# Sample stage and entry of a streaming encoder layer: constants made earlier, state products by 32 rows, first operations reordered

## The chip, the cores and the metric

One core of one Trainium2 chip. The metric is the device time of one execution in microseconds, the median of several runs. In the rows PE is TensorE (PEld its loading of weights), DVE VectorE, ACT ScalarE, POOL GpSimd and SP SyncE, which here issues nearly all plain DMAs. A row with SPq shows SyncE issuing a DMA, not the transfer.

## The reference, cut to what matters

The layer runs over 1024 prompt rows and over 8 sample requests of 16 rows (128 rows, one tile). Cut to what the change touches:

```
mod = silu(c) @ w_ada + b_ada                      # c: 1 prompt row and 8 sample rows, nine in all
h = rmsnorm(x, ln1) * (1 + sc1) + sh1              # sh1, sc1, ... are slices of mod
qa, ka, va, qb, fb, ib, gb = split(h @ w_in)
# (A) attention: s = q k^T / 8 - slope(head) * |distance|, softmax with a sink per head, times v
# (B) recurrence over one block:  b = cumsum(logf)
o = (q k decayed, causal) @ i + (q * exp(b)) @ S
kd = k * exp(b_last - b)
S_new = exp(b_last) * S + kd^T @ i                 # per request and head, S is 64 x 64
ob = rmsnorm(o, o_norm) * silu(g)
x = x + g1 * (concat(oa, ob) @ w_out)
```

After that come a second norm, the router and a mixture of 16 experts. The sample rows attend to a cache of 128 rows and the 16 new ones.

## The kernel before, in words

The kernel is written by hand for each engine: every engine has its own list of instructions, in order, and semaphores join them. Blocks follow one another with a barrier of all engines between them: projection, sampling, mixing, route, experts.

**projection.** The weights of the modulation, w_ada, come in 24 chunks of 128 rows and 2048 columns (load_stage, L311) through a ring of three buffers; TensorE multiplies a chunk with the nine rows of silu(c) (ada, L450). The first eight chunks give shift and scale of the first norm. Their bias (bias4, L334) is loaded into four strips of 32 partitions, ln1 (L337) as a column for each of eight chunks; both stand in SyncE's queue behind the first three chunks. mod_row (L624) adds the bias, TensorE turns the result, and VectorE makes mod_a and mod_b for the two kinds of rows, prompt and sample (L633 to L641). make_h (L643) makes the modulated h of a tile: two operations, a copy to a rounded format by ScalarE (keep_h, L532), and the rest (L659). Every product is done in three passes, high by high, high by low, low by high; split on ScalarE (L536) makes the high part of the weights and split on VectorE (L617) the low part, each in four parts of two chunks. Then come the jobs by group (i, f, q, kv, qa, g), each a row tile or a column tile, over four banks of PSUM (L481 to L505). Chunks 8 to 23 of w_ada are multiplied between the jobs of f and q.

**sampling.** One tile of 128 sample rows. TensorE's list is at L889 to L980: the diagonal, the turned cache, four levels of the decayed products, which VectorE places into a table (place, L1068), the scores, the turned probabilities, the output of the recurrence (L939 and L946), the state products (L954) and the products with the values (L964, L970). VectorE makes the distances of the attention (L1079 to L1090) between the placements. GpSimd spreads i over the requests (L856, zero outside a request's 16 rows), so that one product of 128 rows and 512 columns a head gives all eight requests' state, and decays the old state (L869); VectorE adds the two (L1127), and SyncE stores them (L834). ScalarE and VectorE split the output weights w_out into high and low part in between (L988, L1044), eight parts. SyncE loads, in this order: the new v, the gate, the attention half of w_out (L815), eight sinks (L821), the other half (L822), the state (L824), the router, and mixing's first tile.

**mixing.** Eight prompt tiles. TensorE's list per tile is at L1445 to L1504; the preamble does the turning of q and k and the diagonal of tile 0 (L1442 to L1444). fill (L1337) is the output projection of the tile before, taken apart to stand between the other products. GpSimd makes the gaps and the product of k and q for the diagonal (L1298 to L1328), VectorE begins with constants (L1645 to L1663), among them pick_e, which the router's logits use.

**route** and **experts** follow; the change touches one line of route.

## Time and profile before

| | us |
|---|---|
| median of three runs | 1271.75 (1268.3 to 1272.49) |
| the profiled execution | 1266.32 |
| its span, first to last instruction | 1264.6 |

```profile
span 1264.6 us, 21477 instructions
## 1 busy us (share of the span) xinstructions
PE 1133.5 (90%) x6953; PEld 932.0 (74%) x6954; DVE 732.4 (58%) x1029; ACT 554.3 (44%) x931; POOL 363.5 (29%) x434
...
PE   4799999999876999999998169999999999999993
DVE  0763510452278677787874765536194595856772
ACT  1663421332354555655553144414073365634650
POOL 1001100122254444443340121333332332433322
PEclk9799999999957999999999569999999999999997
DMA  9827781531187432333311663855669779797784
```

The strips cut the span into 40 slices of 31.6 us; a digit is the busy share in tenths, for PEclk the clock granted to TensorE in tenths of full speed. The sample stage lies in slices 12 and 13 (counted from 1), the route in slice 23. In a timeline row the columns are start, duration (both us), engine, line, operation, output<-inputs, shape and count, and in brackets how long the engine sat idle before it and what it waited for.

### The profile page before, as it was taken

To read this page: it belongs to the slowest core of one execution; us is meant where nothing else is said; L and a number is where in the kernel's file an instruction comes from. 1 tells how busy PE (TensorE), PEld (TensorE's weight loads), DVE (VectorE), ACT (ScalarE), POOL (GpSimd) and SP (SyncE) were. 2 spreads that over 40 slices of the span, in tenths; PEclk is the share of its full clock that TensorE was granted. 3 is DMA by queue.
4 is the path that set the end of the run, shared out by engine and by line. 5 is a ranking of instruction groups with operands and counts; after the bars stand their busy time and mean duration, and the time that the engine had idled before them with its cause. 6 is when DMAs were issued, how large, how long until landed. Compare 5 with 4: busy or idle time off the path is not lost. (4 is left out here: it accounts for less than half of the span.)

```text
span 1264.6 us, 21477 instructions
## 1 busy us (share of the span) xinstructions
PE 1133.5 (90%) x6953; PEld 932.0 (74%) x6954; DVE 732.4 (58%) x1029; ACT 554.3 (44%) x931; POOL 363.5 (29%) x434
## 2 busy tenths in 40 slices
PE   4799999999876999999998169999999999999993
PEld 1688888988664777777776157888887888878873
DVE  0763510452278677787874765536194595856772
ACT  1663421332354555655553144414073365634650
POOL 1001100122254444443340121333332332433322
PEclk9799999999957999999999569999999999999997
DMA  9827781531187432333311663855669779797784
GB/s 347 301 93 247 251 296 54 177 120 63 54 224 199 124 112 81 114 113 113 114 51 38 281 234 150 296 170 187 202 235 379 238 277 380 265 390 260 253 317 100
DMA packets 88838, 249.86 MB, mean 198 GB/s; under 512 B 17841, under 2 KB 47281, under 8 KB 75458
## 3 DMA queue, kind: packets, MB, share of 16 engines
q1 hardware_dynamic: 76674, 204.92, 44.8%
q0 software_dynamic: 12096, 44.05, 13.1%
q8 instruction: 41, 0.67, 0.2%
q14 instruction: 27, 0.22, 0.1%
HBM read 205.02 MB, written 43.93 MB: 197 GB/s over the span
## 5 line engine op out<-in xcount | busy, mean ns | idle before, releaser
L2204 PE MATMUL psum<-e_w_h,e_x_h 128*128 128x512 f32 x432 | 172.2, 399 | 9.5 <-DVE w_gu L2317 5.3
L2206 PE MATMUL psum<-e_w_h,e_x_l 128*128 128x512 f32 x432 | 170.0, 394 | 0.0
L2205 PE MATMUL psum<-w_gu,e_x_h 128*128 x432 | 169.9, 393 | 0.0
L2151 POOL DMA_INDIRECT out<-e_work,e_to x26 | 81.1, 3117 | 287.4 <-DVE e_work L2305 277.9
L2317 DVE TENSOR_TENSOR w_gu<-w_gu,e_w_h 128x1024 f32 x128 | 146.9, 1219 | 8.3 <-ACT e_w_h L2260 8.3
L2260 ACT ACTIVATE e_w_h<-w_gu 128x1024 fp32r x128 | 123.2, 1048 | 20.4 <-issue 18.8
L503 PE MATMUL psum<-p_w_h,p_h_h 128*128 128x512 f32 (+1 forms) x288 | 105.9, 368 | 3.9 <-DVE p_h_l L659 3.9
L504 PE MATMUL psum<-p_w_l,p_h_h 128*128 128x512 f32 (+1 forms) x288 | 105.2, 365 | 0.0
L505 PE MATMUL psum<-p_w_h,p_h_l 128*128 128x512 f32 (+1 forms) x288 | 105.2, 365 | 0.0
L2204 PEld LDWEIGHTS psum<-e_w_h,e_x_h 128*128 128x128 f32 x432 | 82.4, 191 | 28.1 <-DVE w_gu L2317 6.5
L2206 PEld LDWEIGHTS psum<-e_w_h,e_x_l 128*128 128x128 f32 x432 | 81.9, 190 | 17.3
L2205 PEld LDWEIGHTS psum<-w_gu,e_x_h 128*128 128x128 f32 x432 | 81.9, 190 | 16.5
L2220 PE MATMUL psum<-e_w_dh,e_u_h 128*128 x216 | 86.6, 401 | 5.7 <-issue 3.5
L2347 DVE TENSOR_TENSOR e_work<-e_work,psum 128x512 f32<-128x512 f32 x27 | 18.5, 687 | 121.7 <-ACT e_work L2289 119.7
L2289 ACT ACTIVATE e_work<-psum 128x512 f32<-128x512 f32 x27 | 16.0, 593 | 162.2 <-PE psum L2206 162.2
L2222 PE MATMUL psum<-e_w_dh,e_u_l 128*128 x216 | 84.4, 391 | 0.0
L2221 PE MATMUL psum<-w_dn,e_u_h 128*128 x216 | 84.3, 390 | 0.0
L2324 DVE TENSOR_TENSOR w_dn<-w_dn,e_w_dh x64 | 74.1, 1222 | 13.5 <-ACT e_w_dh L2270 13.5
L2270 ACT ACTIVATE e_w_dh<-w_dn x64 | 62.4, 1050 | 27.6 <-DMA w_dn<-in_w_e_down 27.6
L1420 PEld LDWEIGHTS psum<-m_q_l,m_gap 64*128 64x128 f32 x896 | 55.0, 187 | 22.0 <-issue 18.8
L1686 DVE COPY_PREDICATED m_pair<-level_mask,psum 128x512 f32<-128x512 int32 x56 | 50.2, 897 | 32.4 <-PE psum L1420 31.7
L1420 PE MATMUL psum<-m_q_l,m_gap 64*128 64x64 f32 x896 | 62.0, 277 | 5.5 <-DVE m_pair L1686 5.4
(389 smaller groups left out, 2464.3 us busy)
## 6 DMA issues: line engine op xcount, KB each, us to landing
w_gu<-in_w_e_gate SPq DMA_DIRECT2D x32, 1024.0 KB, 10.2
w_gu<-in_w_e_up SPq DMA_DIRECT2D x32, 1024.0 KB, 12.6
w_dn<-in_w_e_down SPq DMA_DIRECT2D x16, 2048.0 KB, 11.1
shared<-in_w_ada SPq DMA_DIRECT2D x24, 1024.0 KB, 6.2
p_w_raw<-in_w_in SPq DMA_DIRECT2D x5, 2048.0 KB, 9.2
tok_d<-p_tok SPq DMA_DIRECT2D x27, 256.0 KB, 2.0
feat_d<-p_work SPq DMA_DIRECT2D x12, 576.0 KB, 3.4
p_work<-in_x SPq DMA_DIRECT2D x9, 512.0 KB, 3.8
```

The lines of the kernel that those rows point to most:

```text
L503: pe.matmul(out, h_h[:, k, tile_cols(i)], wh, start=(k == 0), stop=False)
L504: pe.matmul(out, h_h[:, k, tile_cols(i)], wl, start=False, stop=False)
L505: last = pe.matmul(out, h_l[:, k, tile_cols(i)], wh, start=False, stop=(k == KC - 1))
L1420: last = pe.matmul(psum[:, M0 + h % 2, c * P:c * P + HD], gap[r, n % GAPS, c * P:(c + 1) * P], q_l[r, i % 2, c * HD:(c + 1) * HD], start=T ...
L2204: pe.matmul(psum[:, j, :], x_h[:, k, :], wh, start=(k == 0), stop=False)
L2205: pe.matmul(psum[:, j, :], x_h[:, k, :], wl, start=False, stop=False)
L2206: last = pe.matmul(psum[:, j, :], x_l[:, k, :], wh, start=False, stop=(k == KC - 1))
L2220: pe.matmul(psum[:, 5 + j, :], u_h[:, k, :], wh, start=(k == 0), stop=False)
L2221: pe.matmul(psum[:, 5 + j, :], u_h[:, k, :], wl, start=False, stop=False)
L2222: last = pe.matmul(psum[:, 5 + j, :], u_l[:, k, :], wh, start=False, stop=(k == KD - 1))
L2260: nc.scalar.activation(w_h[:, :, k, :], part(w_gu, bass.ds(e % 2, 1), k), ACT.Copy).then_inc(s["wh_ready"], 1)
L2317: dve.tensor_tensor(w.bitcast(F32R), w, w_h[:, :, k, :].bitcast(F32), ALU.subtract).then_inc(s["wl_ready"], 1)
```

## The change

- The bias of the modulation is loaded for nine rows of each strip instead of 32, into a tile that VectorE clears first; ln1 is loaded as eight rows and turned by TensorE.
- ScalarE makes the first part of the weights and then h; VectorE makes the modulation of the prompt kind, then h of tile 0, then the other splits and the sample kind.
- The distances, slopes and sinks of the sample stage are made in the projection (SyncE in the kv jobs, GpSimd in the first qa job, VectorE behind the second), in the part of the chunk ring that is free by then. The score operation multiplies them by the slope itself.
- The state products take the rows of two requests at a time (32 rows). kd is written twice, once with the rows of the odd requests zero and once with those of the even ones, so that each product gives one request. GpSimd's spreading of i is gone, and VectorE decays the state.
- SyncE loads the state ahead of w_out and stores the new state by halves of the requests, eight DMAs instead of four.
- ScalarE's and VectorE's parts of w_out are spread differently in the sample stage; VectorE's state sums come ahead of the norm, o_a ahead of the last two parts.
- Mixing: q and k copied first, the scores ahead of the diagonal of tile 0, the product ahead of the second gap, pick_e later. Two table loads of ScalarE are gone, and one for Silu stands at the end of route.

```diff
 def sample_constants(b):
+    at = b["shared"][:, 4 * D + TOK:6 * D]
+    return at[:, 0:KS], at[:, KS:KS + NKV], at[:, KS + 2:KS + 6].bitcast(I32), at[:, KS + 6:KS + 7], at[:, KS + 7:KS + 8]

 # projection, SyncE
+            sp.wait_ge(s["bias_clear"], 1)
             for j in range(4):
-                sp.dma_start(bias4[32 * j:32 * j + 32, :, :],
-                             b_ada.rearrange("(s j n) -> j s n", s=SB, n=512)[j].partition_broadcast(32)).then_inc(s["bias_loaded"], 16)
-                sp.dma_start(ln1_t[:, :], ln1.rearrange("(k p) -> p k", p=P)).then_inc(s["ln_loaded"], 16)
+                sp.dma_start(bias4[32 * j:32 * j + NT, :, :],
+                             b_ada.rearrange("(s j n) -> j s n", s=SB, n=512)[j].partition_broadcast(NT)).then_inc(s["bias_loaded"], 16)
+            sp.dma_start(ln1_rows, ln1.rearrange("(k p) -> k p", p=P)).then_inc(s["ln_loaded"], 16)
...
+                if name == "kv" and i < 8:
+                    par, j = i // G, i % G
+                        sp.dma_start(sink[par * HD + j * L:par * HD + (j + 1) * L, :], ...).then_inc(b["sink_in"], 16)
 # projection, GpSimd
+                    if i == 0:
+                        pool.wait_ge(s["chunk_used"], SB * KC)
+                        pool.iota(rows_i[:, 0:1], ...); pool.iota(dist, ...)
 # projection, TensorE, behind chunk 3
                     turn_x(0)
+                    pe.wait_ge(s["ln_loaded"], 16)
+                    pe.transpose(psum[:, J0, 0:KC], ln1_rows, ident[0:KC, 0:KC]).then_inc(s["ln_turned"], 1)
 # projection, ScalarE
-            for part in range(4):
+            split(0, 0)
+            keep_h(0)
+            for part in range(1, 4):
                 split(0, part)
-            keep_h(0)
 # projection, VectorE
+            dve.memset(bias4[:, :, :], 0.0).then_inc(s["bias_clear"], 1)
...
+            dve.wait_ge(s["ln_turned"], 1)
+            link(dve.tensor_copy(ln1_t[:, :], psum[:, J0, 0:KC]))
...
-                    dve.wait_ge(s["mod_ready"], 2)
+                    dve.wait_ge(s["mod_ready"], kd + 1)
                 if t == 0:
                     split(0, 0)
-                    split(0, 1)
+            modulation(0, slice(0, 1))
             make_h(0)
-            split(0, 2)
-            split(0, 3)
+            for part in range(1, 4):
+                split(0, part)
+            modulation(1, slice(1, NT))
...
+                    if name == "qa" and i == 1:
+                        sample_distances()
 # sampling, SyncE
+            for c in range(4):
+                sp.dma_start(state[:, c, :, :], ...).then_inc(s["state_loaded"], 16)
             for kv in range(NKV):
                 sp.dma_start(w_raw[kv * HD:(kv + 1) * HD, 0:G, :], ...
-                        sp.dma_start(sink[r, :], ...).then_inc(s["sink_loaded"], 16)
             sp.dma_start(w_raw[:, G:KC, :], ...
-            for c in range(4):
-                sp.dma_start(state[:, c, :, :], ...).then_inc(s["state_loaded"], 16)
...
+            for half in range(2):
+                sp.wait_ge(s["state_ready"], half + 1)
+                n = slice(half * 4, half * 4 + 4)
+                for c in range(4):
+                    sp.dma_start(s_sample[n, 2 * c:2 * c + 2]..., new_state[:, c, n, :]).then_inc(s["stored"], 16)
 # sampling, GpSimd
+            link(pool.tensor_tensor(half_of[:, :, :], row_of[:, 0, :, :], row_of[:, 1, :, :], ALU.add))
+            pool.tensor_tensor(row_par[:, :], half_of[:, 0, :], half_of[:, 1, :], ALU.add).then_inc(s["par_made"], 1)
-            for h in range(8):
-                ins = pool.tensor_tensor(i_m[:, h, :, :], bc(i_b[:, h * HD:(h + 1) * HD], 1, NB), bc(row_of[:, :], 2, HD), ALU.mult)
-            for c in range(4):
-                ins = pool.tensor_tensor(new_state[:, c, :, :], state[:, c, :, :], last_bc(...), ALU.mult)
 # sampling, TensorE
-            for h in range(8):
-                last = pe.matmul(psum[(h % 2) * HD:(h % 2 + 1) * HD, M0 + h // 2, :], kd_tok[:, h * HD:(h + 1) * HD],
-                                 i_m[:, h, :, :].rearrange("p n v -> p (n v)"), start=True, stop=True)
+            for odd in range(2):
+                for c in range(4):
+                    for two in range(4):
+                        for h in range(2):
+                            r, hd = slice(two * 2 * L, (two + 1) * 2 * L), slice((2 * c + h) * HD, (2 * c + h + 1) * HD)
+                            last = pe.matmul(psum[h * HD:(h + 1) * HD, M0 + two, (2 * c + odd) * HD:(2 * c + odd + 1) * HD],
+                                             kd_tok[r, odd, hd], i_b[r, hd], start=True, stop=True)
 # sampling, ScalarE
-            nc.scalar.preload_act_table_set(LN_EXP)
-            act.wait_ge(s["w_attn_loaded"], 2 * 16)
-            split(range(G))
             act.wait_ge(s["top_ready"], 2)
...
-            a(kd_tok[:, :], psum[:, OUT_B, :], ACT.Copy).then_inc(s["kdt_ready"], 1)
+            a(kd_tok[:, 0, :], psum[:, OUT_B, :], ACT.Copy, scale=row_par[:, 0:1])
+            a(kd_tok[:, 1, :], psum[:, OUT_B, :], ACT.Copy, scale=row_par[:, 1:2]).then_inc(s["kdt_ready"], 1)
+            act.wait_ge(s["w_attn_loaded"], 2 * 16)
+            split(range(3))
             act.wait_ge(s["pc_turned"], 1)
...
+            split((3,))
             act.wait_ge(s["w_out_loaded"], 16)
-            split((4, 5))
+            split((4,))
             act.wait_ge(s["ob_mm"], 2)
...
 # sampling, VectorE
-                    ins = dve.tensor_tensor(score[...], src[:, a], bc(penalty[:, kv, :], 1, 2), ALU.add)
+                    ins = dve.scalar_tensor_tensor(out=score[...], in0=bc(dist, 1, 2), scalar=-slope(kv * G) / slope(0),
+                                                   in1=src[:, a], op0=ALU.mult, op1=ALU.add)
...
             place(2)
+            dve.wait_ge(s["state_loaded"], 4 * 16)
+            dve.wait_ge(s["qe_ready"], 1)
+            decay_state(0)
             place(3)
...
+            decay_state(1)
-            split(range(6))
+            split(range(5))
             dve.wait_ge(s["osq_ready"], 1)
             dve.tensor_reduce(o_ss[:, :], o_sq[:, :, :], AX_X, ALU.add).then_inc(s["oss_ready"], 1)
-            split((6,))
+            split((5,))
+            dve.wait_ge(s["dve_decayed"], 2)
+            dve.wait_ge(s["state_mm"], 2)
+            for half in range(2):
+                dve.tensor_tensor(sums, sums, psum[...], ALU.add).then_inc(s["state_ready"], 1)
             dve.wait_ge(s["o_rs"], 2)
...
-            for half in range(2):
-                dve.wait_ge(s["state_mm"], half + 1)
-                dve.tensor_tensor(new, new, psum[...], ALU.add).then_inc(s["state_ready"], 1)
-            split((7,))
             dve.wait_ge(s["pv_mm"], 1)
             dve.tensor_tensor(o_a[:, :, :, :], ...).then_inc(s["oa_ready"], 1)
+            split((6, 7))
 # mixing, GpSimd, tile 0
                 make_gap(t, 0)
-                make_gap(t, 1)
                 pool.tensor_tensor(prod[:, :], fts(t, KB), fts(t, QB), ALU.mult).then_inc(s["prod_ready"], 1)
+                if t == 0:
+                    make_gap(0, 1)
 # mixing, TensorE
             turn_qk(0)
-            for c in range(4):
-                diagonal(0, c)
             for t in range(TP):
                 scores(t, 0)
+                if t == 0:
+                    for c in range(4):
+                        diagonal(0, c)
 # mixing, ScalarE
-            nc.scalar.preload_act_table_set(LN_EXP)
+            keep_qk(0)
             high(0, 0)
+            gap_exp(0, 0)
             high(0, 1)
-            gap_exp(0, 0)
             gap_exp(0, 1)
-            keep_qk(0)
 # mixing, VectorE
-            link(dve.tensor_copy(pick_e[:, :], ident[:, 0:NE]))
-            for j in range(1, 4):
-                link(dve.tensor_tensor(pick_e[:, :], pick_e[:, :], ident[:, j * WR:j * WR + NE], ALU.add))
...
                 rest(t + 1, 0)
+                if t == 0:
+                    link(dve.tensor_copy(pick_e[:, :], ident[:, 0:NE]))
+                    for j in range(1, 4):
+                        link(dve.tensor_tensor(pick_e[:, :], pick_e[:, :], ident[:, j * WR:j * WR + NE], ALU.add))
                 residual(t)
 # route, ScalarE, behind its last copy
+            nc.scalar.preload_act_table(ACT.Silu)
```

## Rows read from the trace of the kernel before

**Rows 1.** Windows: from:to length, busy (count) PE, PEld, DVE, ACT, POOL; clock, DMA share, GB/s.

```profile
42.28:343.00 300.72, 300.71 (x1624) 256.72 (x1624) 113.66 (x146) 112.54 (x208) 38.27 (x38) 0.99 0.46 161
351.30:395.55 44.25, 30.96 (x409) 25.33 (x409) 35.20 (x59) 22.27 (x47) 23.18 (x24) 0.62 0.88 221
...
404.75:690.00 285.25, 273.59 (x2464) 220.93 (x2463) 213.58 (x406) 151.70 (x360) 116.58 (x157) 1.00 0.32 101
```

**Rows 2.** DMA rate from 0 to 45 us, in 40 slices of 1.125 us.

```profile
GB/s 0 33 222 404 408 371 437 386 437 451 260 277 219 187 240 408 422 430 415 422 408 437 430 401 430 386 395 386 380 395 388 239 283 334 286 308 384 402 373 402
```

**Rows 3.** Timeline of TensorE at the entry: chunks 3 and 7, jobs 0 and 1.

```profile
19.37 1.93 PE L453 MATMUL psum<-shared,p_c_t 128*32 128x512 f32 x8 [4.53 <-DMA shared<-in_w_ada]
...
29.31 1.94 PE L453 MATMUL psum<-shared,p_c_t 128*32 128x512 f32 x8 [1.41 <-DMA shared<-in_w_ada]
...
42.28 0.80 PE L503 MATMUL psum<-p_w_h,p_h_h 128*128 128x512 f32 x1 [3.92 <-DVE p_h_l L659]
...
50.55 0.48 PE L503 MATMUL psum<-p_w_h,p_h_h 128*128 128x512 f32 x1
```

**Rows 4.** Timeline of all engines from 33 to 42.2 us.

```profile
34.01 0.22 DVE L641 TENSOR_TENSOR p_mod_a<-p_mod_a,p_ln_t 128x64 f32<-128x64 f32 x1
...
35.05 1.22 DVE L652 TENSOR_TENSOR p_work<-psum,p_mod_a 128x1024 f32<-128x1024 f32 x1
36.13 3.90 ACT L543 ACTIVATE p_w_h<-p_w_raw 128x1024 fp32r<-128x1024 f32 x4 [2.65 <-DMA p_w_raw<-in_w_in]
...
41.01 1.23 DVE L659 TENSOR_TENSOR p_h_l<-p_work,p_h_h 128x1024 fp32r<-128x1024 f32 x1 [1.16 <-ACT p_h_h L534]
```

**Rows 5.** Timeline of all engines from 364 to 392 us, the sample stage.

```profile
364.01 1.97 PE L884 MATMUL psum<-s_q_l,s_gap 64*128 64x64 f32 x16
364.31 1.38 DVE L1090 TENSOR_SCALAR s_penalty<-s_dist 128x144 f32<-128x144 f32 x2
366.04 3.90 ACT L988 ACTIVATE w_oh<-w_out_raw 128x1024 fp32r<-128x1024 f32 x4 [5.23 <-DMA w_out_raw<-in_w_out]
369.06 1.29 DVE L1075 COPY_PREDICATED s_pair<-level_mask,psum 128x256 f32<-128x256 int32 x2
...
370.49 1.97 PE L884 MATMUL psum<-s_q_l,s_gap 64*128 64x64 f32 x16 [4.51 <-DVE s_pair L1075]
...
376.98 1.02 ACT L1019 ACTIVATE s_pc_t<-psum 128x1024 f32<-128x1024 f32 x1 [2.84 <-PE psum L932]
...
378.91 1.48 PE L946 MATMUL psum<-s_state,s_q_m 64*32 64x64 f32 x128
...
380.32 3.65 PE L954 MATMUL psum<-s_i_m,s_kd_tok 128*64 128x512 f32 x16
...
386.92 2.35 DVE L1127 TENSOR_TENSOR shared<-shared,psum 128x1024 f32<-128x1024 f32 x2
```

**Rows 6.** Timeline of SyncE in the sample stage.

```profile
358.20 14.52 SPq L824 DMA_DIRECT2D s_state<-in_state_in  x4
...
388.16 2.99 SPq L834 DMA_DIRECT2D out<-shared  x4
```

**Rows 7.** Waits of SyncE from 343 to 404 us: total, times, longest.

```profile
SPq L748 <- DMA out<-shared: 3.2, 1, 3.2
```

**Rows 8.** Timeline of all engines from 395 to 440 us, the start of mixing.

```profile
395.55 1.28 ACT L1526 ACT_TABLE_LOAD   x1 [2.56 <-PEq L109]
397.14 2.36 DVE L1653 TENSOR_TENSOR m_pick_e<-m_pick_e,ident 128x16 f32<-128x16 f32 x3
398.20 1.27 POOL L1306 TENSOR_TENSOR m_prod<-feat 128x512 f32<-128x512 f32 x1
...
399.53 1.86 PE L1438 MATMUL psum<-m_head_cols,m_prod 128*128 128x2 f32 x8 [2.64 <-POOL m_prod L1306]
403.33 0.80 PE L1346 MATMUL psum<-w_oh,m_lhs_h 128*128 128x512 f32 x1
...
432.86 1.22 DVE L1721 TENSOR_TENSOR m_x<-psum,shared 128x1024 f32<-128x1024 f32 x1 [1.41 <-PE psum L1352]
```

More of the change, by code:

```diff
@@ L50 @@
 WIN = 128
+KS = WIN + L
 NE = 16
@@ L760, in sampling @@
         state = sb("state", [P, 4, NB, HD])
[L761 to L766 removed]
+        dist, sink = sample_constants(b)[0:2]
         eps = sb("eps", [P, 1])
```

134 lines of the change are left out of this document (58 added, 76 removed).

## The prediction

> **What bounds the kernel now.** I read the table of stages first [rows 1]. Between 42.28 and 343 us TensorE is busy 300.71 of 300.72 us, and in the mixing stage from 404.75 us on 273.59 of 285.25. In these two the order of the other engines' work costs next to nothing, and whatever starts TensorE earlier moves the end by as much. The sample stage (351.3 to 395.55) is different: VectorE is busy 35.20 of 44.25 us, TensorE 30.96 at a granted clock of 0.62, and the DMA engines 0.88 of the time. There a chain through several engines sets the end. The change works ahead of the first TensorE stretch, in the sample stage and in the first operations of mixing, so I read timelines at these three places: TensorE's for the entry [rows 3], all engines' for the rest [rows 4, 5, 8], and SyncE's queue with its own waits [rows 6, 7]. The sum is made against the profiled execution, 1266.32 us for a span of 1264.6. The median of the runs is 1271.75, 5.4 above it; I take the difference over unchanged.
>
> **The entry: from the last modulation chunk to the first projection job.** Eight chunks of w_ada (1 MB each, a ring of three buffers) feed TensorE, which waits for the DMA 4.53 us before chunk 3 and 1.41 us before chunk 7 [rows 3]. The DMA rates are in slices of 1.125 us [rows 2]: about 410 GB/s, but 260, 277, 219, 187 and 240 in the slices from 11.25 to 16.9 us. Those five slices move 1.33 MB, which at 410 takes 3.2 us; 2.4 us go to small packets. What stands in the queue there is the bias (four DMAs of 32 rows, 6 KB a row, 0.79 MB) and ln1, 1024 single elements. Nine rows are 0.22 MB, which saves 1.4 us, and ln1 becomes eight rows of 512 B. Together 3.8 us at chunk 3. At chunk 7 I count on less: the ring allows the last two loads only when TensorE is done with chunks 3 and 4, which at 1.93 us a chunk [rows 3] now come closer together than the loads behind them. I take 2.9 us (bounds 2.0 and 3.8).
>
> New here are a clearing of the bias tile on VectorE, which SyncE awaits. Behind that wait stand the bias, ln1 and chunks 3 to 7. VectorE does it as its first operation, while SyncE still issues four or five loads, so it is over in time: cost 0, and were it not, each us late is a us at chunk 3. TensorE's turning of ln1 is a single transpose of eight rows behind chunk 3; one more wait on a load that stands ahead of chunk 4 in the same queue: 0.1 us, taken as 0.
>
> After chunk 7 (call its start T, 29.31) the first job starts at T + 12.97 (42.28). In between: modulation for both kinds (the second kind 0.8 us, from 34.23 to 35.05), h in two operations of 1.2, ScalarE's four weight copies from 36.13 to 40.03, its copy of h, and VectorE's rest of h from 41.01 to 42.24 [rows 4]. Now one weight copy comes ahead of h: the weights land at T + 6.8, the copy ends at T + 7.8, h's copy at T + 8.9; VectorE has its one split done at T + 9.1 if the order of the copies is followed, and the rest of h at T + 10.3. The first job starts 2.6 us sooner. Not all of it stays. VectorE then does three splits (3.6) and the second kind of modulation (0.8) before the next tile's h, so that tile is ready about T + 19.6, while the first job and the next turning end at T + 18.6. The second job started at 50.55, T + 21.24 [rows 3]; now at T + 19.6, so 1.65 us stay. From there on TensorE is as full as before. The entry gains 2.9 + 1.65 = **4.5 us** (bounds 3.4 and 5.6).
>
> **Constants in the projection.** Eight sink DMAs move from the sample stage's queue to SyncE's kv jobs, one a job, ahead of that job's store; the two iotas go to GpSimd and nine small VectorE operations behind a qa job. TensorE has four banks there and VectorE is busy 113.66 of 300.72 us [rows 1], so I cost them at nothing. If the cover failed, the price would be their length, 4 to 5 us once, in one job.
>
> **The sample stage.** (a) The penalty ends at 365.69 [rows 5], 1.6 us after TensorE's scores are done (its next level starts at 364.01). With the distances ready and the slope inside the score operation, VectorE starts its scores 1.55 us sooner, and the pair placement at 369.06, for which TensorE waits 4.51 us, moves by the same. (b) ScalarE's four weight copies (366.04 to 369.94, held by their DMA) no longer stand ahead of the exponentials: 2.2 us sooner there. (c) ScalarE then pays a second kd copy (0.6) and three weight copies before the probabilities are copied, so that copy (376.98 now) gains only 1.0. (d) The state products: sixteen passes of 512 columns, 3.65 us, become 64 products of 32 rows, 64 wide. The products next to them on TensorE have the same shape turned round (64 rows, 32 wide) and take 1.48 us for 128 passes [rows 5]. I take 1.5: 2.15 us gained. TensorE is through with them at 380.2 instead of 383.97. (e) VectorE, which also decays the state now (2.4 us in two pieces, GpSimd's share gone; one piece stands ahead of the last placement, which the output products need, and waits for the state's load, which is now issued at 352 instead of 358.20 [rows 6] and so is in time), has by my order its state sums from 383.2 to 385.5 instead of 386.92 to 389.27, ahead of the norm. (f) The stage ends with the stores: SyncE issues them from 388.16 to 391.15 [rows 6] and waits 3.2 us more [rows 7], to 394.35. From the first issue to the end are 6.2 us, and eight half stores move the same bytes. The first can go at 384.4; the two loads of mixing's first tile are still ahead of it in the queue, so I start it at 385. The end is then 391.2, **3.1 us** sooner. The other end, o_a with its turning and copies, no longer waits for the state sums and a split and comes about as much sooner, and VectorE's two last splits end at 390. Bounds: 0 (if something else holds the stage) and 3.8.
>
> Here the Trainium skill speaks against the change: "TensorEngine Tiling (Array Packing)", section "Performance Considerations", gives each matmul an overhead of about 60 cycles however small it is. 128 passes would then be an estimated 3.2 us at 2.4 GHz, the gain of (d) 0.45 instead of 2.15, and the time some 1.5 us longer. The trace does not agree with it for tiles that lie side by side: 128 passes in 1.48 us are 11.6 ns each.
>
> **Mixing's first operations.** TensorE waits 2.64 us for GpSimd's product, then does the diagonal (1.86), the scores (2.0) and starts its first weight product at 403.33 [rows 8]. Now the scores fill that wait: q and k are copied by ScalarE first, without the table load (1.28) ahead. The product is made behind one gap pair instead of two; it started at 398.20, 2.65 after the stage's start, and comes about 1.2 sooner. Turning, copies, scores and diagonal then end at about 402.0: **1.3 us**, and VectorE's preamble, shorter by pick_e (2.36 and a copy), lets the first probabilities come in time, 0.1 more. pick_e now stands before the first residual, where VectorE waits 1.41 us for TensorE [rows 8]. Alone, without GpSimd beside it, I expect it to fit; at its old length it would push the next tile by up to 1.2. I take 1.4 (bounds 0 and 2). The other table loads (one removed, Silu's moved to the route) lie in ScalarE's idle time: 0.
>
> **Sum.** 4.5 + 3.1 + 1.4 = 9.0 us. The profiled execution would be 1257.3, the median 1262.7; I say 1262.5.
>
> **Rivals.**
> 1. *The transfers hold the ends.* Chunk 7 doesn't move because its load waits for TensorE, and the stores don't start sooner since the queue is still full. For it: the DMA share of 0.88 [rows 1]. Against it: rates of half the full one at the entry [rows 2] and the stores' late first issue [rows 6]. What stays is 1.65, 0.5 and 1.4: 1268.2.
> 2. *The weights of the output projection come late.* The state's 1 MB in short runs is now ahead of them; its four issues took 14.52 us [rows 6], and the weight copies now stand ahead of the probabilities' copy on ScalarE, and behind that the state products, sums and stores. They are needed at about 373; they landed at 366.04 [rows 5]. The state alone shifts them by 5 us, to 371. If the queue took the full 14.52, they land at 380.5, the stage loses 4 instead of gaining 3: 1269.8. Against it: those issues stood behind 4 MB of weights. Half way: 1266.
> 3. *Slower: the 32-row products don't lie side by side.* TensorE's levels, 128 wide, take 1.97 us for 16 passes, 0.123 each [rows 5]; 128 of these are 15.8 us, 14.3 more than I count, and everything behind them in the stage moves: 1277. It decides from 0.08 us a pass, where the 9.0 us are used up. For it: four row groups and two column groups read and write at once, a form not in this trace. Against it: the 128 neighbours at 11.6 ns.
>
> **Chances.** Forecast 0.70 (own range 1259 to 1266), rival 1 0.12, rival 2 0.12, rival 3 0.05, the rest 0.01. A difference of 0.3%, 3.8 us, is about what can be told from none: below 1267.9 lie the forecast, three quarters of rival 2 and half of rival 1, 0.85; within it 0.10; slower 0.05. The range of 8 in 10: 1257.5 to 1268.5, by the bounds of the three parts (3.4 + 0 + 0 and 5.6 + 3.8 + 2) cut where rival 1 begins.
>
> **What would show it.** Right: chunk 7 at 26 to 27 us, the first job near 36.7 and the second near 46; the state products at 1.5 us, the first store near 3.7 us sooner relative to the stage's start; the first weight product of mixing 6.5 us after its start; the expert stage as long as before. Wrong: a stall of more than 1.5 us between the first two jobs, ScalarE waiting for its weights ahead of the probabilities' copy, the stage still ending with the stores at its old length, or a pause of TensorE at the second tile of mixing.

## The result and the profile after

| | before | after |
|---|---|---|
| median of 20 runs each, us | 1272.34 | 1267.32 |
| lowest and highest | 1265.58, 1276.34 | 1262.37, 1271.81 |
| ratio, with its 95% interval | | 0.9964 (0.9949 to 0.9978) |
| profiled execution, and its span | 1266.32, 1264.6 | 1267.36, 1265.6 |

The kernel became 0.36% faster, some 4.6 us (5.0 by the medians), where I had forecast 9.0. The two profiled executions alone would say the opposite, since the one after is 1 us longer. The experts stage behind the change decides that: from TensorE's first product there to the end it took 523.3 us in the profile of before and 529.9 after, and between 524 and 533 in the others below. So gains are read at landmarks in front of it. The experts' first product, of the kernel before and after:

```profile
741.27 1.97 PE L2189 MATMUL psum<-ident,e_work 128*128 128x128 f32 x8 [8.11 <-DMA e_work<-h_d,e_from]
```

```profile
735.71 1.97 PE L2212 MATMUL psum<-ident,e_work 128*128 128x128 f32 x8 [7.97 <-DMA e_work<-h_d,e_from]
```

5.56 us ahead there. The rows of after that answer to [rows 3]: chunk 3, chunk 7, the first two jobs. TensorE's timeline:

```profile
18.36 1.93 PE L472 MATMUL psum<-shared,p_c_t 128*32 128x512 f32 x8 [2.85 <-DMA shared<-in_w_ada]
28.36 1.06 PE L472 MATMUL psum<-shared,p_c_t 128*32 128x512 f32 x8 [1.46 <-DMA shared<-in_w_ada]
38.61 0.79 PE L524 MATMUL psum<-p_w_h,p_h_h 128*128 128x512 f32 x1 [3.36 <-DVE p_h_l L683]
47.58 0.50 PE L524 MATMUL psum<-p_w_h,p_h_h 128*128 128x512 f32 x1 [0.36 <-DVE p_h_l L683]
```

Chunk 3 came 1.0 us sooner (19.37 before) instead of 3.8, chunk 7 0.95 (29.31) instead of 2.9, the first job 3.67 and the second 2.97. The DMA rates after, for [rows 2], in slices of 1.125 us from 0 to 45:

```profile
GB/s 0 33 222 433 401 401 422 401 430 444 270 186 123 328 422 415 430 415 393 299 408 401 211 444 390 402 406 400 386 386 237 113 341 330 266 382 400 373 402 404
```

The hole between 11.25 and 16.9 us is four slices long (270, 186, 123, 328) where it was five, though the bias now has 0.22 MB instead of 0.79. The sample stage after, for [rows 5]: TensorE, then VectorE's state sums and SyncE's stores.

```profile
373.25 1.73 PE L963 MATMUL psum<-s_state,s_q_m 64*32 64x64 f32 x128
375.11 1.18 PE L974 MATMUL psum<-shared,s_kd_tok 32*64 32x64 f32 x88
380.62 0.90 PE L974 MATMUL psum<-shared,s_kd_tok 32*64 32x64 f32 x40 [4.33 <-issue]
381.45 1.98 PE L984 MATMUL psum<-shared,s_pc_t 128*64 128x64 f32 x32
...
381.65 2.35 DVE L1138 TENSOR_TENSOR shared<-shared,psum 128x1024 f32<-128x1024 f32 x2 [1.61 <-PE psum L974]
...
382.90 4.46 SPq L866 DMA_DIRECT2D out<-shared  x8
```

In the midst of the state products, at a place with no wait in TensorE's list, it stops for 4.33 us ("issue": it waits for nothing that the profile shows). The products themselves are as cheap as I took them: 88 passes in 1.18 us, 13.4 ns each. Behind the stop the clock is the lower one: the first value products take 1.98 us, before 1.10. The stage, from TensorE's first product in it (348.42) to its first in mixing (390.33), is 41.91 us; before 44.26. Mixing after, for [rows 8]: first product, first weight product, the last slow one, the second placement level.

```profile
390.33 1.30 PE L1453 MATMUL psum<-ident,tok 128*128 128x128 f32 x5 [2.91 <-PEq L110]
396.62 0.77 PE L1367 MATMUL psum<-w_oh,m_lhs_h 128*128 128x512 f32 x1
...
400.60 0.63 PE L1367 MATMUL psum<-w_oh,m_lhs_h 128*128 128x512 f32 x1
...
401.70 1.11 PE L1441 MATMUL psum<-m_q_l,m_gap 64*128 64x64 f32 x16
```

The first weight product stands 6.29 us behind mixing's first product (before 403.33 - 395.59 = 7.74), as forecast. But eleven weight products run slower than the 0.40 us of the higher clock, instead of three (the granted clock is 0.50 from 390.4 to 400.6 us), and the second level stands at 11.37, before at 406.92 - 395.59 = 11.33: nothing is left of it there.

### The profile page after: what moved, and what is told of

Read it like the earlier page. It is cut to its first block and busy times, and to the rows that moved or that the text cites. A ratio compares the mean times of both kernels' runs of the same rounds, so it can differ in the third digit from the quotient of the medians.

```text
span 1265.6 us, 21695 instructions
## 1 busy us (share of the span) xinstructions
PE 1136.6 (90%) x7066; PEld 937.6 (74%) x7067; DVE 728.5 (58%) x1031; ACT 553.0 (44%) x930; POOL 352.7 (28%) x424
## 5 line engine op out<-in xcount | busy, mean ns | idle before, releaser
L2174 POOL DMA_INDIRECT out<-e_work,e_to x26 | 84.5, 3249 | 288.9 <-DVE e_work L2328 288.9
L2340 DVE TENSOR_TENSOR w_gu<-w_gu,e_w_h 128x1024 f32 x128 | 147.0, 1219 | 10.3 <-ACT e_w_h L2283 10.3
L2283 ACT ACTIVATE e_w_h<-w_gu 128x1024 fp32r x128 | 123.3, 1048 | 21.1 <-issue 16.4
## 6 DMA issues: line engine op xcount, KB each, us to landing
w_gu<-in_w_e_up SPq DMA_DIRECT2D x32, 1024.0 KB, 13.4
```

The lines of the kernel that those rows point to most:

```text
L2283: nc.scalar.activation(w_h[:, :, k, :], part(w_gu, bass.ds(e % 2, 1), k), ACT.Copy).then_inc(s["wh_ready"], 1)
L2340: dve.tensor_tensor(w.bitcast(F32R), w, w_h[:, :, k, :].bitcast(F32), ALU.subtract).then_inc(s["wl_ready"], 1)
```

## The experiments

Fifteen kernels ran, each derived from the kernel after, except one. Landmarks come from one profiled execution each; where a part is unedited, several of them show how far it moves by itself.

### The stop of TensorE in the sample stage

**Moved.**
```diff
             level(2)
+            for _ in range(20):
+                pe.transpose(psum[:, OUT_B, 0:P], ident[:, :], ident[:, :])
             level(3)
```

> Twenty transposes into a bank that nobody reads are put ahead of TensorE's third placement level in the sample stage, where it waits 2.95 us anyway; the rest is the changed kernel. In the changed kernel TensorE stops for 4.33 us behind the 88th of the 128 passes of the state products, at a place with no wait in its list. Theory 1, supply: the engine ran out of instructions, since 216 passes in 3.0 us (each a load and a product) use them faster than they come in past full DMA queues; what counts is the number of instructions. The stop then comes 20 passes earlier: behind about 68 passes of the state products, and lasts about as long (4 to 5 us). Theory 2, data: these passes themselves wait (for a copy, a bank, the products before). The stop stays behind 88 passes.

**With fewer bytes in the queue.**
```diff
             sp.wait_ge(s["zeros_made"], 1)
+            sp.wait_ge(s["state_mm"], 2)
             for half in (slice(0, D // 2), slice(D // 2, D)):
```

> SyncE issues the four stores of zeros and mixing's first two loads (2.9 MB in all) only when the state products are through; the rest is the changed kernel. Mixing's loads then come late, so only the stretch up to the state sums is to be read. Theory 1, supply: instructions come through the same DMA engines as the loads; without 2.9 MB in the queue the stop of 4.33 us in the state products falls under 2 us, and the state sums start 1.6 us sooner in the stage. Theory 1b, supply at a fixed price: the stop stays at 4 to 5 us, whatever the queues hold. Theory 2, data: it stays too, and a shift of the instructions (the run beside this one) doesn't move it, which tells 2 from 1b.

**With half as many state products.**
```diff
-                             kd_tok[r, odd, hd], i_b[r, hd], start=True, stop=True)
+                             kd_tok[r, hd], i_two[r, :, hd], start=True, stop=True)
...
+            pool.tensor_tensor(i_two[:, :, :], bc(i_b, 1, 2), bc(row_par[:, :], 2, QW), ALU.mult).then_inc(s["par_made"], 1)
```

> The rows are masked in i (GpSimd, two copies, early) instead of in kd, so that one product of 32 rows and 128 columns gives two requests: 32 state products instead of 64, 64 passes instead of 128, and one copy less on ScalarE. Theory 1, supply: the limit is reached at the same number of passes, so the stop now falls 24 passes into the products with the values, where the state sums don't wait for it: the state products end about 375.5, the sums start at about 380 at the latest instead of 381.65, by VectorE's own order, and the sample stage is 1 to 1.6 us shorter. Theory 2, data: no stop is left anywhere, since the passes that waited are gone, or it stays in the state products. If theory 1 holds and the stop is gone altogether, the supply had caught up by then; the stage is then 2 us shorter, TensorE's clock stays up, and mixing's first weight products run at 0.40 us instead of 0.63.

TensorE's timeline in the three kernels, in this order:

```profile
377.43 0.94 PE L976 MATMUL psum<-shared,s_kd_tok 32*64 32x64 f32 x68 [1.02 <-ACT s_cache_t L1043]
382.42 1.25 PE L976 MATMUL psum<-shared,s_kd_tok 32*64 32x64 f32 x60 [4.05 <-issue]
```

```profile
376.51 1.18 PE L975 MATMUL psum<-shared,s_kd_tok 32*64 32x64 f32 x88
379.42 1.00 PE L975 MATMUL psum<-shared,s_kd_tok 32*64 32x64 f32 x40 [1.73 <-issue]
```

```profile
376.12 1.21 PE L977 MATMUL psum<-s_i_two,s_kd_tok 32*64 32x128 f32 x64
377.26 0.92 PE L987 MATMUL psum<-shared,s_pc_t 128*64 128x64 f32 x24
383.13 0.69 PE L987 MATMUL psum<-shared,s_pc_t 128*64 128x64 f32 x8 [4.96 <-issue]
```

Twenty passes more ahead, and the stop falls behind 68 passes instead of 88; 64 passes fewer, and it falls 24 passes into the value products, as counted. So it goes by the number of instructions, not by what they work on. With 2.9 MB held back it is 1.73 us long, at the same place, and the sums start 31.5 us after the stage's start instead of 33.2. From 374 to 381 us the DMA engines are busy 0.02 of the time there, in the kernel after all of it. So what is late is something that comes through the DMA engines: 2.6 of the 4.33 us go with the load on them, 1.73 are left without it. The trace shows one transfer of the kind "instruction" (0.02 MB; the page counts 42 of this queue with 0.69 MB, 16.4 KB each) in the stretch from 378 to 379 us of the kernel after, shortly ahead of the restart, and none from 374 to 378:

```profile
q8 instruction: 1, 0.02, 7.5%
```

In the kernel with nearly idle engines such a transfer lies between 376 and 377 us, ahead of its stop, which begins at 377.69. The profile names no wait; that TensorE waits for this transfer is inferred from the count, the load and the time of the transfer together.

By the Trainium skill, "Runtime: NRT & Kernel Launch", section "Instruction fetch mechanics", instructions come in blocks of 16 KiB, 256 of them, over a DMA queue that the sequencer drives, and crossing a block is mostly hidden. The runs agree with the blocks' size, but here the crossing is not hidden: 3.4 to 5.1 us with full queues, 1.73 with nearly idle DMA engines.

The halved products shortened the stage to 389.75 - 349.78 = 39.97 us. A stop is still there, so that expectation's last sentence, on a clock that stays up, was not put to the test. The next kernel has no stop, and ten of mixing's first weight products run slower than 0.40 us there too.

**The state products of the kernel before.**
```diff
-                             kd_tok[r, odd, hd], i_b[r, hd], start=True, stop=True)
+            for h in range(8):
+                last = pe.matmul(psum[(h % 2) * HD:(h % 2 + 1) * HD, M0 + h // 2, :], kd_tok[:, h * HD:(h + 1) * HD],
+                                 i_m[:, h, :, :].rearrange("p n v -> p (n v)"), start=True, stop=True)
```

> The state products are again eight products of 128 rows and 512 columns (16 passes, 3.65 us), with i spread over the requests by GpSimd, which has nothing else to do then; order, decay, stores and the rest as in the changed kernel. Theory 1, supply: slow passes give the instructions time to come, so no stop of more than 1 us is left in state and value products; the state sums start about 31.6 us after the stage's start, by VectorE's own order, instead of 33.2, and the stage is 40.2 to 41 us long instead of 41.9: the 32-row form itself gained nothing, the other edits of the stage all of it. Theory 2: the 32-row form is worth the 2.15 us of my sum in spite of the stop; the stage is then 43 us or longer.

```profile
374.73 1.49 PE L969 MATMUL psum<-s_state,s_q_m 64*32 64x64 f32 x128
376.14 3.65 PE L977 MATMUL psum<-s_i_m,s_kd_tok 128*64 128x512 f32 x16
379.63 1.10 PE L987 MATMUL psum<-shared,s_pc_t 128*64 128x64 f32 x32
...
380.37 2.35 DVE L1139 TENSOR_TENSOR shared<-shared,psum 128x1024 f32<-128x1024 f32 x2
```

No stop, and the value products at the higher clock. The sums start 30.9 us after the stage's start instead of 33.2, without a wait, and the stage takes 389.12 - 349.49 = 39.63 us, 2.3 less than with the 32-row products (mean of nine kernels 41.91; 39.61 in the last kernel below, which has the old products too). The form that I counted as a gain of 2.15 us costs 2.3; the stage's other edits gain 4.6. And without a stop in front of the sums the form gains nothing either: with the halved products, which take 1.21 us instead of 3.65, the sums start 30.9 us after the stage's start as well, by VectorE's own order.

### The loads of the entry

**How wide the bias is, and ln1.** The bias for 32 and for sixteen rows, and ln1 as a column:
```diff
-                sp.dma_start(bias4[32 * j:32 * j + NT, :, :], ...partition_broadcast(NT))
+                sp.dma_start(bias4[32 * j:32 * j + 32, :, :], ...partition_broadcast(32))
```

> The bias is loaded for 32 rows of each strip again; ln1 by rows and the rest as in the changed kernel. Chunk 3 started at 19.37 us before and at 18.36 after. Theory 1, rows per engine: the nine rows (108 packets under 8 KB) took from 11.4 to 14.2 us in the slices of the trace, the 32 rows (384 such packets) from 11.4 to 15.0, so the nine rows gave only 0.8 us and all 32 cost chunk 3 no more than that: it starts at 18.9 to 19.3. Theory 2, bytes: 0.57 MB more at 410 GB/s are 1.4 us, so chunk 3 starts at 19.7 or later, and the ln1 rows had cost rather than gained.

```diff
+                sp.dma_start(bias4[32 * j:32 * j + 16, :, :], ...partition_broadcast(16))
```

> The bias is loaded for sixteen rows of each strip, the rest as in the changed kernel. With nine rows chunk 3 started at 18.32 to 18.62 us in four profiles of the same entry, and chunk 7 at 28.36 once and at 29.70 to 29.75 three times, 3.6 us behind chunk 6, with the DMA rate down to 146 to 262 GB/s in the two slices around 25 us; with 32 rows chunk 7 stood at 28.87 and no slice there was under 371. Theory 1, uneven: nine rows load only some of the DMA engines, and these stay behind until the eighth chunk. Sixteen rows then have no low slice around 25 us, chunk 7 follows chunk 6 by 2.5 to 2.8 us and starts at 27.5 to 28.9. Theory 2, bytes: sixteen rows are 0.17 MB more than nine, so chunk 3 starts 0.4 us later, about 18.9, and chunk 7 too, at 29.5 or later.

```diff
-            sp.dma_start(ln1_rows, ln1.rearrange("(k p) -> k p", p=P))
+                sp.dma_start(ln1_t[:, :], ln1.rearrange("(k p) -> p k", p=P))
```

> ln1 is loaded as a column of single elements again, without TensorE's turning; the bias with nine rows and the rest as in the changed kernel. Theory 1: the 1024 elements took one slice of 1.1 us of the queue (about 1000 packets under 512 B between 15 and 16 us of the trace of the kernel before), so chunk 3 starts at 19.2 to 19.8 us instead of 18.3 to 18.6, and that is all of what the entry's loads gained. Theory 2: the elements run beside other packets and cost 0.3 us or less: chunk 3 at 18.3 to 18.9.

**What is read.** Nine rows of 6 KB, each from a different place; the kernel leaves out the true bias:
```diff
-                             b_ada.rearrange("(s j n) -> j s n", s=SB, n=512)[j].partition_broadcast(NT))
+                             w_ada[NT * j:NT * j + NT, 0:SB * 512].rearrange("p (s n) -> p s n", n=512))
```

> The four bias loads keep their shape (nine rows of three pieces of 2 KB each), but every row is read from another place of the weights instead of the same place nine times; the modulation is therefore computed with other numbers in place of the bias. Chunk 3 started at 18.3 to 18.6 us with nine rows, 19.05 with sixteen, 18.67 with 32 and 14.89 with four rows and nothing repeated. Theory 1, repeated reading: transfers that read one place many times are slow whatever their rows; chunk 3 then starts at 15 to 16.5. Theory 2, shape or number of the loads: chunk 3 stays at 18.2 to 18.7.

The loads did not keep their pieces. The packets from 10 to 16 us of the kernel after, then of this one:

```profile
DMA packets 350, 1.65 MB, mean 275 GB/s; under 512 B 60, under 2 KB 68, under 8 KB 176
```

```profile
DMA packets 279, 1.66 MB, mean 277 GB/s; under 512 B 60, under 2 KB 68, under 8 KB 104
```

Of 2 KB and more, but under 8 KB, there are 108 packets in the first and 36 in the second: here each row came as one piece of 6 KB.

**Four rows instead of four times nine.**
```diff
-            for j in range(4): sp.dma_start(bias4[32 * j:32 * j + NT, :, :], ...)
+            sp.dma_start(bias_rows, b_ada[0:SW].rearrange("(j n) -> j n", n=512))
...
+                if i == 6:
+                    for j in range(4):
+                        pe.matmul(psum[32 * j:32 * j + 32, ADA, :], sel[:, j, :], bias_rows, start=False, stop=False, ...)
```

> For the first modulation only its own part of the bias is loaded ahead of chunk 3, as four rows of 2 KB, and TensorE spreads it over the nine rows by a product with a selection matrix ahead of chunk 6, where it waits for the DMA; the rest of the bias is loaded behind the second group of weights. If the low slices from 11 to 15 us come from the loading of the bias, whatever its rows, they are gone: about 2 us at chunk 3, which starts at 15.8 to 16.6, chunk 7 at 25.8 to 27 and the first job at 36 to 37.3, if the weights come sooner too. If they come from something else (the ring, the start of the queue), chunk 3 stays at 18.3 or later. If the weights of the first job, which landed at 35.1 us in the changed kernel, don't come sooner, the first job stays at 38.6.

**The same four rows by four loads; and nine rows with only the piece that is needed first.**
```diff
-            sp.dma_start(bias_rows, b_ada[0:SW].rearrange("(j n) -> j n", n=512))
+            for j in range(4):
+                sp.dma_start(bias_rows[j:j + 1, :], b_ada[j * 512:(j + 1) * 512].unsqueeze(0))
```

> As the kernel with the first bias as four rows spread by TensorE, but the four rows of 2 KB come by four loads instead of one, as many loads as the nine-row bias has. With one load chunk 3 stood at 14.89 us, with four loads of nine rows and three pieces each at 18.3 to 18.6. Theory 1, number of loads: chunk 3 at 17.5 or later. Theory 2, what the loads carry (108 pieces against 4): chunk 3 stays at 14.8 to 15.3.

```diff
-                sp.dma_start(bias4[32 * j:32 * j + NT, :, :], ...[j].partition_broadcast(NT))
+                sp.dma_start(bias4[32 * j:32 * j + NT, 0, :], ...[j, 0].partition_broadcast(NT))
...
             load_w(1)
+                sp.dma_start(bias4[32 * j:32 * j + NT, 1:SB, :], ...[j, 1:SB].partition_broadcast(NT))
```

> The bias by nine rows as in the changed kernel, but ahead of chunk 3 only the first modulation's piece of each row (4 loads, 36 pieces of 2 KB instead of 108); the other two pieces behind the second group of weights. Theory 1, number of loads: chunk 3 stays at 18.2 to 18.7. Theory 2, pieces, at a price for each: a third of the 3.5 us between 14.9 and 18.4 is left, so chunk 3 at 15.8 to 16.4, and the first job 1.5 to 2.5 us sooner than in the changed kernel's profiles (38.6 to 40.5).

| kernel | pieces of the bias ahead of chunk 3 (2 KB where not said) | chunk 3 | chunk 7 | first job |
|---|---|---|---|---|
| before, two profiles | 384, ln1 as a column | 19.37, 19.23 | 29.31, 29.30 | 42.28, 42.21 |
| after, and five others with this entry | 108 | 18.31 to 18.62 | 28.36 to 29.75, mean 29.25 | 38.61 to 40.52, mean 39.62 |
| 32 rows | 384 | 18.67 | 28.87 | 39.13 |
| sixteen rows | 192 | 19.05 | 29.94 | 40.18 |
| nine rows, ln1 as a column | 108 | 18.58 | 29.59 | 39.83 |
| nine rows from different places | 36 of 6 KB | 18.28 | 29.24 | 39.56 |
| nine rows, first piece only | 36 | 15.79 | 26.65 | 36.95 |
| four rows, four loads | 4 | 14.97 | 26.41 | 36.74 |
| four rows, one load | 4 | 14.89 | 27.00 | 37.35 |

Between nine and 32 rows chunk 3 moves by 0.7 us at most. ln1's form moves it by 0.3 at most with nine rows, and by 0.6 to 0.7 between the kernel before and the one with 32 rows. Against the last row's 14.89, the bias by rows of 6 KB costs 3.4 to 4.2 us at any width, and with the first 2 KB of each row 0.9. The number of pieces does not set this price: 36 pieces of 2 KB cost 0.9, 36 of 6 KB 3.4, and 108 of 2 KB 3.4 to 3.7. The number of loads is ruled out, and repeated reading isn't needed for the price. With sixteen rows chunk 3 and chunk 7 came where that expectation had them by the bytes (18.9, 29.5 or later), but with 32 rows chunk 3 came sooner than either of its theories had it, against the bytes. The two low slices around 25 us don't come from few engines: with sixteen rows (269, 226) they are as they were with nine. The DMA rates of the kernels with 32 rows, with nine rows' first piece, and with four rows in one load:

```profile
GB/s 0 33 211 444 393 422 430 415 437 437 209 279 229 248 400 415 422 415 422 430 408 422 371 415 386 411 402 397 384 393 331 96 382 280 253 380 386 386 386 421
```

```profile
GB/s 0 33 182 408 437 437 401 422 437 422 332 335 437 386 437 401 437 437 386 408 233 430 368 406 406 402 386 382 198 147 384 302 353 390 390 382 331 184 284 368
```

```profile
GB/s 0 33 182 466 371 437 430 415 444 415 426 422 401 400 386 313 422 320 393 335 262 371 390 393 402 402 391 388 367 350 306 239 355 386 386 382 280 195 308 422
```

The four slices from 11.25 to 15.75 us read 209 to 279, then 332 to 437, then 400 to 426. Why 36 rows of 6 KB hold the queue about as long as 128 stays open; the length of a row is what moved it.

### Mixing, and how far a profile repeats

The mixing stage of the kernel before, on the rest of the kernel after; and the kernel before once more:
```diff
             turn_qk(0)
+            for c in range(4):
+                diagonal(0, c)
             for t in range(TP):
                 scores(t, 0)
-                if t == 0:
-                    for c in range(4):
-                        diagonal(0, c)
```

> The whole mixing stage as in the kernel before, the rest as changed. Before, the first weight product came 7.74 us after the stage's first product and the second placement level 11.3 to 11.6 after; changed, 6.30 and 10.8 to 11.7: the 1.44 us are gone at the second level, as the first weight products run at 0.63 us (the lower clock) for longer. Theory 1: the clock gives the gain back; the second level stands at 11.2 to 11.7 here too, so the reordering is worth 0 to 0.4 us. Theory 2: the stop in the sample stage leaves the clock low into mixing whatever its order, and the reordering is worth 1.4 by itself: the second level here at 12.5 or later.

> The kernel before once more, unchanged, to see how far the landmarks move from one execution to the next. If its first profile was typical: chunk 3 at 19.4 us, chunk 7 at 29.3, the first job at 42.3, the sample stage 44.2 us long without a stop of TensorE in the state products, and mixing's second placement level 11.4 us after mixing's start.

Of the kernel with the old mixing: its first product, first weight product, a later one, the second level:

```profile
390.31 1.30 PE L1451 MATMUL psum<-ident,tok 128*128 128x128 f32 x5 [2.91 <-PEq L110]
...
398.05 0.79 PE L1365 MATMUL psum<-w_oh,m_lhs_h 128*128 128x512 f32 x1
...
401.19 0.41 PE L1368 MATMUL psum<-w_ol,m_lhs_h 128*128 128x512 f32 x1
...
402.46 1.11 PE L1439 MATMUL psum<-m_q_l,m_gap 64*128 64x64 f32 x16
```

Its second level stands at 12.15 us, between what the two theories expected; with the new order it stood at 10.71 to 11.69 in thirteen kernels (mean 11.24, the one with mixing's loads held back left out). The weight products turned fast at 401.2, 10.9 us after the stage's start, in the kernel after at 401.0, 10.7 after. So the clock rises at about the same time in either order, and what the new order does earlier it does at the lower clock. It seems to be worth 0.9 us beside the old order in this kernel, but only 0.2 against the kernel before (11.33 and, in the second profile, 11.60), where the clock rose sooner. One run of the old order does not settle it. The kernel before repeats well: its sample stage took 44.26 us both times, its entry differed by 0.1.

### Joined

Masked i with 32 state products, the first bias as four rows, and the norms' three repeated loads behind the second group of weights:
```diff
             load_w(1)
+            sp.dma_start(o_norm_w[:, :], o_norm.partition_broadcast(P))
+            for n, src in enumerate((q_norm, k_norm)):
+                sp.dma_start(norm_w[:, n, :], src.partition_broadcast(P))
```

> Three edits on the changed kernel: the masked i with 32 state products, the first bias as four rows spread by TensorE, and the three other loads that repeat one row (the norms' weights) issued behind the second group of weights. With the bias as four rows alone chunk 3 stood at 14.9 us, but chunks 6 and 7 followed only at 23.9 and 27.0, beside those loads. If they held them up: chunk 7 at 25 to 26.3, the first job at 35 to 36.5, the sample stage's start at 345 to 347 (before 351.3 and 351.7), its length 39.5 to 40.5 us (before 44.26), and the time 9 to 11 us under the kernel before, a ratio of 0.991 to 0.993. If the chunks are held by the ring alone: chunk 7 at 27, the first job at 37.3, the start at 347.2, and a ratio of 0.993 to 0.995.

> The joined kernel with the state products of the kernel before (eight products of 128 rows and 512 columns, i spread by GpSimd) instead of the 32 products of 32 rows. Alone this gave a sample stage of 39.63 us without a stop of TensorE, the 32 products 39.97 and, joined, 40.33. Theory: the entry as in the joined kernel (first job 36.0, the stage's start at 345.8), the stage 39.6, no stop; the time 0.4 to 1 us under the joined kernel's, which this comparison can't tell from none: a ratio of 0.988 to 0.993 to the kernel before. Rival: without the stop the loads and the products meet otherwise, the stage takes 41 us or more and the ratio is 0.993 or above.

TensorE in the joined kernel: chunk 3, the first job, the stage's first product, the stop, mixing's first product.

```profile
14.88 1.07 PE L475 MATMUL psum<-shared,p_c_t 128*32 128x512 f32 x8 [0.98 <-DMA shared<-in_w_ada]
...
36.03 0.79 PE L532 MATMUL psum<-p_w_h,p_h_h 128*128 128x512 f32 x1 [2.76 <-DVE p_h_l L693]
...
345.84 2.08 PE L924 MATMUL psum<-shared 64*128 64x128 f32 x16 [8.36 <-PEq L110]
...
378.52 1.11 PE L998 MATMUL psum<-shared,s_pc_t 128*64 128x64 f32 x17 [4.31 <-issue]
...
386.17 1.30 PE L1465 MATMUL psum<-ident,tok 128*128 128x128 f32 x5 [2.73 <-PEq L110]
```

It took 1260.63 us (median of 4 runs, the kernel before beside it 1272.24 of 7): a ratio of 0.9908 (0.9881 to 0.9936), below the interval of the kernel after. With the old state products it took 1263.34 (5 runs, before 1271.9 of 8), a ratio of 0.9930 (0.9904 to 0.9955): no stop, a stage of 39.61 us, but its entry came out later in the profile (first job 37.82, stage start 347.63), which that edit doesn't touch. The two intervals overlap, so which form is better is not decided; both beat the kernel after by their medians, the first by its interval too. That the three repeated loads held up chunks 6 and 7 isn't shown either: in this last kernel they stood at 24.71 and 27.19 without them.

## Why the prediction was wrong

| step | forecast | measured |
|---|---|---|
| entry, the loads (chunk 7) | 2.9 | 0.05 (29.30 to a mean of 29.25) |
| entry, the order of splits and h | 1.65 | 2.0 |
| sample stage | 3.1 | 2.4 (44.26 to a mean of 41.91 in nine kernels) |
| mixing, to the second level | 1.4 | 0.2 (11.47 to a mean of 11.24) |
| sum | 9.0 | 4.6 |

The measured means are of the kernels above in which that part is unedited; the order's 2.0 is the stage's start, 351.52 to a mean of 349.47 in six kernels, less the 0.05. Their sum is the 4.6 us of the ratio.

- **The loads: the mis-sized term, 2.85 us of the 4.4 that are missing.** I priced the hole in the DMA rates [rows 2] as 1.4 us for the bytes of the rows left out and 2.4 for small packets ("Nine rows are 0.22 MB, which saves 1.4 us, and ln1 becomes eight rows of 512 B. Together 3.8 us at chunk 3"). Chunk 3 came only 0.85 us sooner (19.30 to a mean of 18.45); by the kernels above ln1's form is worth 0.7 of it at most and the rows 0.2 (18.67 with 32). The place was right, for without the 36-row bias chunk 3 does come 4.4 us sooner than before. But the price hangs on the length of a row, 6 KB, which the change kept, and hardly on the number of rows. The ring took what was left, at the place where I expected it to take 0.9: SyncE issues chunk 7's load only behind TensorE's work on chunk 4, at 23.94 and 24.29 us before and at 23.05 to 24.52 (mean 23.88) after. The profile of the kernel after alone would have flattered the step: its chunk 7 is the earliest of six. The estimate by the Trainium skill, "DMA: Bandwidth & Descriptors", section "Why a DMA increments its semaphore by 16 and not by 1", 0.4 us less for nine rows on nine engines, can't be told from these runs: by it sixteen rows on sixteen engines take as long as nine on nine, and chunk 3 stood at 19.05 us there.
- **The order in the entry.** The first job stands at T + 10.25 (forecast 10.3), the second at T + 19.22 (19.6), with a stall of 0.36 us between them (1.0 forecast). This step held, and gave 0.35 more than counted.
- **The sample stage.** From the first store to the end I took 6.2 us; it was 4.46 + 1.7 = 6.2. The first store was expected 33.7 us after the stage's start and came at 34.5; that is the whole miss of 0.75. Inside it two errors nearly cancel. The state products, step (d), count as 2.15 gained and cost 2.3, by a stop that I had no rival for: I weighed how fast the passes run, not how fast their instructions come. Their 2.15 would not have arrived without the stop either, since the sums then wait for VectorE's own order and not for TensorE. The other edits gain 4.6, since VectorE with its penalty gone and its order changed is through sooner than my sum had it: without the stop the sums start 30.9 us after the stage's start (31.9 in my sum) and the first store goes at 32.1. The 60 cycles a product of the Trainium skill, "TensorEngine Tiling (Array Packing)", section "Performance Considerations", did not come into it: the passes took 13.4 ns.
- **Mixing.** The first weight product came 1.45 us sooner (forecast 1.3). That it would carry through was wrong: I took the weight products at their old speed, and eight more of them ran slower than 0.40 us, nearly all at 0.63. The clock had already been 0.62 in the row of the sample stage [rows 1], and the slow first products lie just behind 403.33 in the trace of before; the step asked when the work starts and not at which clock.
- **The rivals.** The time, 1267.3, lies inside the range of 8 in 10 (up to 1268.5) but outside the forecast's own (1259 to 1266), by the first rival's 1268.2. Half of that rival came true: chunk 7 does not move, and its load does wait for TensorE. But that is not all that holds it, since with a small bias the load goes at 19.6 to 21.1 us and chunk 7 comes 2 to 3 us sooner, with the same ring. The other half did not occur: the first store came 2.3 us sooner in the stage. The second did not occur: in the profile after, ScalarE doesn't wait for the weights ahead of the probabilities' copy. The third did not either, though its place was the right one.
- **Signs named beforehand.** "Chunk 7 at 26 to 27 us" failed, and with it the first job at 36.7 and the second at 46. The state products at 1.5 us failed by the stop, and the first store came 2.3 us sooner in the stage instead of 3.7. The stall between the jobs, the weights of w_out and the second tile of mixing behaved as expected; the experts stage scatters too much to be judged.

## What to carry to other kernels

A hole in the DMA rates says where time is lost, not what fills it: before pricing it by bytes, change rows, their length, pieces and loads one at a time, and count the packets to see that an edit changed only what it should. Before replacing a few long products by many short ones, ask whether the work behind waits for them at all, count the instructions in the dense stretch and look at what the DMA queues hold then; instructions come through the DMA engines too. And an edit that starts work sooner is worth the difference at the first landmark behind the slow-clock stretch, not at the first instruction.

## What the runs showed of the hardware

- 216 passes in 3.0 us on TensorE, beside full DMA queues, ended in a stop of 3.4 to 5.1 us in every kernel that kept the short products, and of 1.73 us with the engines nearly idle, always at the same count of instructions to within a pass: one transpose fewer ahead of it moved it from 88 to 89 passes, eight passes more to 80, twenty to 68. With slow passes among them there was none.
- A bias of 36 rows of 6 KB held the chunk behind it by 3.4 to 3.7 us, in three pieces a row or in one, and 128 such rows by 3.8; 36 rows of 2 KB by 0.9.
- TensorE's clock rose 9 to 12 us after mixing's first product in every kernel, whether TensorE had stopped in the stage before or not and whichever order the first products had.
